# All eleven hidden slabs of the dense channel mixer with token blocks stationary and gate and up streamed together

## The chip, the cores and the metric

The program runs on one core of one Trainium2 chip. The metric is the device time of one execution in microseconds (us), lower is better. The profile names the engines PE (TensorE, matmuls), PEld (its loads of the stationary operand), DVE (VectorE), ACT (ScalarE), POOL (GpSimd) and SP (SyncE, which issues the weight transfers).

## The reference, cut to what matters

256 tokens of width 1024 go through two layers. Each layer is a mixer of four branches and then a channel mixer: dense in layer 0, two of eight experts in layer 1. The change touches the dense channel mixer alone:

```
def swiglu(h, w_gate, w_up, w_down):
    return (jax.nn.silu(h @ w_gate) * (h @ w_up)) @ w_down

h = rmsnorm(x, ln_ffn_g[0])                    # (256, 1024)
x = x + swiglu(h, dense_w_gate[0], dense_w_up[0], dense_w_down[0])   # 1024 -> 2816 -> 1024
```

Everything is float32. The kernel splits each float32 operand into a high part (float32r) and a low part (the rest), and makes a product of three matmuls: high by high, high by low, low by high.

## The kernel before

**Weights come as a stream of units.** A unit is 128 partitions by 2048 float32 (1 MB). SP loads unit s into one of six slots of `raw`; ACT copies it to `w_hi` (`split_hi`, L337), DVE writes `raw - w_hi` over the unit in place (`split_lo`, L345; the names `w_lo_mix` and `w_lo_moe` are views of `raw`). PE waits for `hi_ready` and `lo_ready` of the unit. A slot comes free by `unit_used`, which PE raises when it has done with a unit. Both ACT and DVE walk the stream in order: `ahead(s)` on either engine splits unit s + 2, and where these calls stand between the other work of the engine is written out by hand.

**The dense stage** has 11 slabs of 256 hidden channels, and three units for each: gate, up, and the down rows of the slab. Its first unit is `base`; slab i of 1 to 10 has gate unit s = base + 2 + 3(i - 1), up unit s + 1, and unit s + 2 is the down unit of slab i - 1. PE's work on slab i is called a step here.

**Slab 0** keeps h stationary, one block of 128 tokens at a time (`slab0`): each matmul streams 512 columns, 256 of gate and 256 of up (`two_units`). The result has tokens on partitions. ACT takes silu of the first 256 columns, DVE multiplies by the last 256, PE turns the product by four transposes (`turn_slab0`, L1600), and ACT and DVE split it from PSUM into `pair_hi` and `pair_lo`, the stationary operand of the down product. For PE the gap between the two blocks is filled by `turn_x`.

**Slabs 1 to 10** keep the weights stationary (`project`): 48 matmuls of 256 columns (all tokens) for gate into one bank, 48 for up into another. The result has hidden channels on partitions, so nothing is turned. A step on PE is: gate, up, then the down product of the slab before (`down`, 24 matmuls of 512 columns). On ACT a step is `ahead(s)`, the high copy of the product of the slab before, `ahead(s + 1)`, silu of the new gate, `ahead(s + 2)`; on DVE `ahead(s)`, the low part, `ahead(s + 1)`, `ahead(s + 2)`, the new product.

**The end of the stage** is written out on PE: after the up half of slab 10 come the down product of slab 9 for token block 0 (12 matmuls), of slab 10 for block 0 (12, raises `sum0_done`), of slab 9 for block 1 (12), and of slab 10 for block 1 in two parts of 6, with `turn_x(2, 0)` (L1374, eight transposes of the normed tokens of the next mixer) between them. `sum0_done` starts the chain update of x, norm, scaling, at whose end `turn_x(2, 0)` can run.

The expert stage of layer 1 (L1746 and around) already has the scheme of slab 0 for one block of 128 rows.

Of the kernel before, what the change touches and what calls it, by code (L numbers as in the profile page):

```python
# [111 lines left out]
def trunk(nc, x, small, tables, layer_weights, gains, stream1, stream2, out):  # L112
    ctx = ExitStack()
    with ctx:
# [136 lines left out]
        slab0_done = sem("slab0_done")  # L251
        slab0_turned = sem("slab0_turned")
# [229 lines left out]
        def _(act):  # L482
# [178 lines left out]
            def dense():  # L661
                base = MIX_UNITS

                def silu0(b):

                    if b == 0:
                        act.wait_ge(slab0_done, 1)
                    else:
                        act.wait_ge(unit_used, base + 2)
                    nc.scalar.activation(gate_buf[:, 0, b * 256:(b + 1) * 256], bank[2 * b][:, 0:256],  # L670
                                         ACT.Silu).then_inc(silu0_ready if b == 0 else silu_ready, 1)

# [3 lines left out]
                silu0(0)  # L676
                ahead(base)
                ahead(base + 1)
                silu0(1)

                def step(j, more=0, slab0=False):
                    i = 1 + j
                    s = base + 2 + 3 * j
                    ahead(s, more)
                    if slab0:
                        act.wait_ge(slab0_turned, 1)
                        copy(pair_hi[0][:, 0:512], bank[0][:, :]).then_inc(act_hi_ready, 1)
                    else:
                        act.wait_ge(act_ready, at(i, (2, more[1]) if more else 0))
                        copy(pair_hi[j][:, 0:512], gate_buf[:, j, :]).then_inc(act_hi_ready, 1)  # L690
                    ahead(s + 1, more)
                    act.wait_ge(unit_used, at(s + 1, more))
                    nc.scalar.activation(gate_buf[:, i % 2, :], bank[i % 2][:, :],
                                         ACT.Silu).then_inc(silu_ready, 1)
                    ahead(s + 2, more)
# [110 lines left out]
        def _(dve):  # L806
# [253 lines left out]
            def dense():  # L1060
# [6 lines left out]
                def product(parity, n, used):  # L1067

                    dve.wait_ge(silu_ready, n)
                    dve.wait_ge(unit_used, used)  # L1070
                    tt(gate_buf[:, parity, :], gate_buf[:, parity, :], bank[2 + parity][:, :],
                       ALU.mult).then_inc(act_ready, 1)

                def split_product(parity, n):
                    dve.wait_ge(act_hi_ready, n)
                    low(pair_lo[parity][:, 0:512], gate_buf[:, parity, :],
                        pair_hi[parity][:, 0:512]).then_inc(act_lo_ready, 1)

                def product0(b):

                    dve.wait_ge(silu0_ready if b == 0 else silu_ready, 1)
                    part = gate_buf[:, 0, b * 256:(b + 1) * 256]
                    tt(part, part, bank[2 * b][:, 256:512], ALU.mult).then_inc(act0_ready if b == 0 else act_ready, 1)

                def step(j, more=0, slab0=False):
                    i = 1 + j
                    s = base + 2 + 3 * j
# [17 lines left out]
                with dve.Fori(1, (SLABS - 1) // 2) as it:  # L1105
                    for j in range(2):
                        step(j, (6, it))
# [807 lines left out]
```

## Time and profile before

| | us |
|---|---|
| median of three runs | 1532.78 (1529.87 to 1533.74) |
| the profiled execution | 1531.25 |
| its span | 1528.6 |
| PE busy | 1480.4 (97%) |
| DVE busy | 1102.9 (72%) |
| ACT busy | 916.2 (60%) |
| dense stage, about 283 to 471 us of the span | 188 |

The profile is of one execution; 2.65 us of its time lie outside the span. A matmul's row shows its start and its own duration; matmuls are pipelined, so what one costs is the distance from its start to the next start. "Idle before" is counted from the modelled end of the work before it.

### The profile page before, as it was taken

Reading aid. Unit: us, or ns where it says so; the run is one execution under the profiler, and the core shown is the slowest. Engines: PE = TensorE matmul, PEld = TensorE weight load, DVE = VectorE, ACT = ScalarE, POOL = GpSimd, SP = SyncE. Lnnn points to the kernel's source line nnn. Section 1 sums busy time; section 2 is a strip of 40 time slices with the busy share of each in tenths; the row PEclk is TensorE's granted clock in tenths of the full one; section 3 lists DMA queues with packets and bytes.
Section 4 is the critical chain, followed back from the end, with each engine's and each line's share of the span. In section 5 each row is a group of like instructions: output and inputs, shape, how many; then the busy total and the mean of one; then the engine's idle time right before and its main releaser. Section 6 shows DMA issues by size and latency. Waiting matters only on the chain.

```text
span 1528.6 us, 21267 instructions
## 1 busy us (share of the span) xinstructions
PE 1480.4 (97%) x7806; PEld 1264.9 (83%) x7806; DVE 1102.9 (72%) x1005; ACT 916.2 (60%) x928; POOL 36.3 (2%) x49
## 2 busy tenths in 40 slices
PE   6999999999999999999699999999999999999996
PEld 5998888899998998888678888888888888888884
DVE  4575665654445667555688988888888898988996
ACT  5544334643336544343577877777777787877773
POOL 0000000000000000000010000000000000000100
PEclk9999999999999999999699999999999999999999
DMA  7544546566665535454599999999999999999981
GB/s 276 184 147 154 219 171 234 188 221 209 209 224 178 175 144 194 166 186 172 234 372 402 387 391 362 403 364 389 385 368 396 368 398 378 366 400 364 400 340 41
DMA packets 61799, 426.55 MB, mean 279 GB/s; under 512 B 6897, under 2 KB 6897, under 8 KB 12721
## 3 DMA queue, kind: packets, MB, share of 16 engines
q1 hardware_dynamic: 55584, 402.99, 69.3%
q0 software_dynamic: 5872, 21.76, 3.6%
q10 hardware_dynamic: 288, 1.05, 0.2%
q8 instruction: 38, 0.62, 0.2%
q14 instruction: 17, 0.13, 0.0%
HBM read 411.61 MB, written 14.16 MB: 279 GB/s over the span
## 4 chain that ended last, share of the span: by engine, by line
PE 94%; DVE 3%; ACT 2%; issue 1%; DMA 1%; DVEq 0%; SPq 0%; ACTq 0%
PE bank L1337 91%; DVE w_lo_mix L345 1%; PE bank L1746 1%; ACT w_hi L337 1%; DMA raw<-stream 1%; PE bank L1700 0%; PE bank L1419 0%; ACT merged L517 0%; ACT h_hi L484 0%; PE bank L1661 0%; PE bank L1506 0%; DVE xs L816 0%; PE bank L1374 0%; DVE route L816 0%; ACT merged L484 0%
## 5 line engine op out<-in xcount | busy, mean ns | idle before, releaser
L345 DVE TENSOR_TENSOR w_lo_mix<-raw,w_hi 128x2048 fp32r<-128x2048 f32 (+1 forms) x287 | 597.7, 2107 | 218.1 <-ACT w_hi L337 218.0
L337 ACT ACTIVATE w_hi<-raw 128x2048 fp32r<-128x2048 f32 (+1 forms) x407 | 722.1, 1811 | 2.8 <-DMA raw<-stream 1.9
L1337 PE MATMUL bank<-w_hi,pair_hi 128*128 128x512 f32 x920 | 367.9, 400 | 0.0
L1337 PE MATMUL bank<-w_hi,pair_lo 128*128 128x512 f32 x920 | 360.3, 392 | 0.0
L345 DVE TENSOR_TENSOR w_lo_moe<-raw,w_hi 128x2048 fp32r<-128x2048 f32 x120 | 271.5, 2284 | 0.0
L1337 PE MATMUL bank<-w_lo_mix,pair_hi 128*128 128x512 f32 x604 | 236.4, 391 | 0.0
L1337 PE MATMUL bank<-h_hi,w_hi 128*128 128x256 f32 x736 | 209.6, 285 | 1.3 <-DVE w_lo_mix L345 1.3
L1337 PE MATMUL bank<-h_lo,w_hi 128*128 128x256 f32 x736 | 208.2, 283 | 0.0
L1337 PE MATMUL bank<-h_hi,w_lo_mix 128*128 128x256 f32 x736 | 208.2, 283 | 0.0
L1337 PEld LDWEIGHTS bank<-w_hi,pair_lo 128*128 128x128 f32 x920 | 173.3, 188 | 37.1
L1337 PEld LDWEIGHTS bank<-w_hi,pair_hi 128*128 128x128 f32 x920 | 173.5, 189 | 32.6
L1337 PE MATMUL bank<-w_hi,h_hi 128*128 128x512 f32 x368 | 146.6, 398 | 7.1 <-DVE h_lo L824 5.0
L1337 PE MATMUL bank<-w_lo_mix,h_hi 128*128 128x512 f32 x368 | 144.2, 392 | 0.0
L1337 PE MATMUL bank<-w_hi,h_lo 128*128 128x512 f32 x368 | 144.1, 391 | 0.0
L1337 PEld LDWEIGHTS bank<-h_hi,w_hi 128*128 128x128 f32 x736 | 141.1, 192 | 3.3 <-ACT w_hi L337 1.7
L1337 PEld LDWEIGHTS bank<-h_lo,w_hi 128*128 128x128 f32 x736 | 141.2, 192 | 0.4
L1337 PEld LDWEIGHTS bank<-h_hi,w_lo_mix 128*128 128x128 f32 x736 | 141.2, 192 | 0.0
L1337 PE MATMUL bank<-w_hi,act_hi 128*128 128x512 f32 x352 | 137.2, 390 | 3.2 <-DVE act_lo L816 3.2
L1337 PE MATMUL bank<-w_hi,act_lo 128*128 128x512 f32 x352 | 137.0, 389 | 0.0
L1337 PEld LDWEIGHTS bank<-w_lo_mix,pair_hi 128*128 128x128 f32 x604 | 114.2, 189 | 21.7
L1337 PE MATMUL bank<-w_lo_moe,pair_hi 128*128 128x512 f32 x316 | 123.2, 390 | 0.0
L484 ACT ACTIVATE act_hi<-bank 128x256 fp32r<-128x256 f32 x88 | 33.8, 384 | 132.8 <-PE bank L1746 132.8
(167 smaller groups left out, 1310.0 us busy)
## 6 DMA issues: line engine op xcount, KB each, us to landing
raw<-stream SPq DMA_DIRECT2D x383, 1024.0 KB, 5.2
slot_rows<-slot_buf POOLq DMA_DIRECT2D x14, 512.0 KB, 6.8
slot_buf<-slot_rows POOLq DMA_DIRECT2D x7, 512.0 KB, 9.4
y_rows<-merged POOLq DMA_DIRECT2D x7, 512.0 KB, 4.7
weights_small<-layer_weights POOLq DMA_DIRECT2D x2, 768.0 KB, 7.1
xs<-x SPq DMA_DIRECT2D x2, 512.0 KB, 7.0
weights_small<-gains POOLq DMA_DIRECT2D x2, 512.0 KB, 6.1
out<-merged ACTq DMA_DIRECT2D x2, 512.0 KB, 2.7
```

Source lines behind the costliest of these rows:

```text
L337: last = nc.scalar.activation(w_hi[:, start:start + cols.stop - cols.start], raw_of(s)[:, cols], ACT.Copy)
L345: last = nc.vector.tensor_tensor(lo_of(s)[:, cols], raw_of(s)[:, cols], w_hi[:, start:start + cols.stop - cols.start].bitcast(F32), ALU.su ...
L484: return nc.scalar.activation(dst, src, ACT.Copy, scale=scale)
L1337: return nc.tensor.matmul(dst, lhs_t, rhs, start=start, stop=stop)
L1746: last = nc.tensor.transpose(bank[2][:, f * P:(f + 1) * P], gate_flat[:, f * P:(f + 1) * P], ident)
```

## The change

The scheme of slab 0 is used for all slabs. `slab0` becomes `slab(i, s, b)`, which waits for both units s and s + 1 at its start; `turn_slab0` becomes `turn_slab(p, n)`. A step on PE is now `turn`: block 0 of slab i, the four transposes of slab i - 1, block 1 of slab i; then the down product of slab i - 1 as before. Gate and up units are given back together at the end of block 1. Slab i takes the two banks 2p and 2p + 1 (p = i mod 2), one for each block, and the transposes write into bank 2p.

ACT takes silu in two parts of 256 columns and the high copy from PSUM; DVE multiplies in two parts and takes the low part from PSUM. Their loops now begin with slab 1. At the end of the stage `turn_slab(0, SLABS)` stands behind the down product of slab 9 for block 0, and the down product of slab 9 for block 1 is cut into two parts, one ahead of the sum of block 0 and one behind it.

```diff
 # PE
-                def step(j, more=0):
-                    i = 1 + j
-                    s = base + 2 + 3 * j
-                    if more or j:
-                        pe.wait_ge(act_ready, at(i - 1, (2, more[1]) if more else 0))
-                    project(s, bank[i % 2][:, :], more=more)
-                    if not more and j == 0:
-                        turn_slab0()
-                    project(s + 1, bank[2 + i % 2][:, :], more=more)
+                def slab(i, s, b, more=0):
+                    await_split(s + 1, more)
+                    for k in range(DC):
+                        if not more and i == 0:
+                            await_h(1, b, k)
+                        last = mm3(bank[2 * (i % 2) + b][:, :].rearrange("p (j c) -> p j c", j=2),
+                                   h_part(k, b * P, P), two_units(s, k), k == 0, k == DC - 1)
+                    if b == 0:
+                        last.then_inc(slab_half_done, 1)
+                    else:
+                        last.then_inc(unit_used, 2)
+                def turn(i, s, n, more=0):
+                    slab(i, s, 0, more)
+                    turn_slab((i - 1) % 2, n)
+                    slab(i, s, 1, more)
...
                 down(late + 7, 1, SLABS - 1, 0)
+                turn_slab(0, SLABS)
+                down(late + 7, 1, SLABS - 1, 1, parts=(0,))
                 down(late + 8, 0, SLABS, 0, complete=True).then_inc(sum0_done, 1)
-                down(late + 7, 1, SLABS - 1, 1).then_inc(unit_used, 1)
+                down(late + 7, 1, SLABS - 1, 1, parts=(1,)).then_inc(unit_used, 1)
                 down(late + 8, 0, SLABS, 1, complete=True, parts=(0,))
                 turn_x(2, 0)
                 down(late + 8, 0, SLABS, 1, complete=True, parts=(1,)).then_inc(unit_used, 1)
 # ACT
-                step(0, slab0=True)
-                step(1)
-                with act.Fori(1, (SLABS - 1) // 2) as it:
+                with act.Fori(0, (SLABS - 1) // 2) as it:
                     for j in range(2):
-                        step(j, (6, it))
-                act.wait_ge(act_ready, SLABS)
-                copy(pair_hi[0][:, 0:512], gate_buf[:, 0, :]).then_inc(act_hi_ready, 1)
+                        i = 1 + j
+                        s = base + 2 + 3 * j
+                        more, slabs = (6, it), (2, it)
+                        ahead(s, more)
+                        silu(i % 2, at(i + 1, slabs), at(s + 2, more), 0)
+                        slab_hi(j, at(i, slabs))
+                        ahead(s + 1, more)
+                        silu(i % 2, at(i + 1, slabs), at(s + 2, more), 1)
+                        ahead(s + 2, more)
+                slab_hi(0, SLABS)
                 ahead(base + DENSE_UNITS - 1)
 # DVE
+                        ahead(s, more)
+                        product(i % 2, at(i + 1, slabs), 0)
+                        slab_lo(j, at(i, slabs))
+                        ahead(s + 1, more)
+                        product(i % 2, at(i + 1, slabs), 1)
+                        ahead(s + 2, more)
+                slab_lo(0, SLABS)
                 ahead(base + DENSE_UNITS - 1)
```

How the order moves, at the places of which the prediction speaks. In these rows a name ahead of the arrow is what is written, names behind it what is read; an x and a number mean that many in a row.

PE, in the first step behind slab 0, around the transposes of slab 0. Before, at the end of the gate half of slab 1:

```order
L1337 MATMUL bank<-h_lo,w_hi 128x256
L1337 MATMUL bank<-h_hi,w_lo_mix 128x256
L1600 MATMUL bank<-vec,gate_buf 128x128 x4
L1337 MATMUL bank<-h_hi,w_hi 128x256
L1337 MATMUL bank<-h_lo,w_hi 128x256
```

Now, between the two blocks of slab 1:

```order
L1315 MATMUL bank<-w_hi,h_hi 128x512
L1315 MATMUL bank<-w_lo_mix,h_hi 128x512
L1315 MATMUL bank<-w_hi,h_lo 128x512
L1581 MATMUL bank<-vec,gate_buf 128x128 x4
L1315 MATMUL bank<-w_hi,h_hi 128x512
```

The 96 matmuls of 256 columns of a slab have become 48 of 512, and the four transposes, which stood in one step of ten, stand in each, and once more ahead of the last down products.

DVE, from the last product of slab 10 to the first update of x for the next mixer (`xs`). Before:

```order
L345 TENSOR_TENSOR w_lo_mix<-raw,w_hi 128x2048
L1069 REGISTER_ALU
L816 TENSOR_TENSOR gate_buf<-gate_buf,bank 128x512
L1105 REGISTER_ALU
L1105 COMPARE_AND_BRANCH
L816 TENSOR_TENSOR pair_lo<-gate_buf,pair_hi 128x512
L345 TENSOR_TENSOR w_lo_mix<-raw,w_hi 128x2048
L816 TENSOR_TENSOR xs<-xs,bank 128x512 x2
```

Now:

```order
L809 TENSOR_TENSOR gate_buf<-gate_buf,bank 128x256
L343 REGISTER_ALU
L345 TENSOR_TENSOR w_lo_mix<-raw,w_hi 128x2048
L1076 REGISTER_ALU
L1076 COMPARE_AND_BRANCH
L809 TENSOR_TENSOR pair_lo<-bank,pair_hi 128x512
L345 TENSOR_TENSOR w_lo_mix<-raw,w_hi 128x2048
L809 TENSOR_TENSOR xs<-xs,bank 128x512 x2
```

The low part of a weight unit that stood ahead of the last product now stands between the last product and the low part of slab 10 (`pair_lo`).

ACT, the same place, from the last silu (`gate_buf`) on. Before:

```order
L693 ACTIVATE gate_buf<-bank 128x512
L335 REGISTER_ALU
L337 ACTIVATE w_hi<-raw 128x2048
L699 REGISTER_ALU
L699 COMPARE_AND_BRANCH
L484 ACTIVATE pair_hi<-gate_buf 128x512
L337 ACTIVATE w_hi<-raw 128x2048
```

Now:

```order
L669 REGISTER_ALU
L670 ACTIVATE gate_buf<-bank 128x256
L337 ACTIVATE w_hi<-raw 128x2048
L685 REGISTER_ALU
L685 COMPARE_AND_BRANCH
L484 ACTIVATE pair_hi<-bank 128x512
L337 ACTIVATE w_hi<-raw 128x2048
```

The split of a unit still stands between silu and the high copy; but silu now follows the last matmul of the slab, where it followed the gate half, one half earlier.

## Rows read from the trace of the kernel before

**Rows 1.** The page: the chain that ended last, share of the span by engine.

```profile
PE 94%; DVE 3%; ACT 2%; issue 1%; DMA 1%; DVEq 0%; SPq 0%; ACTq 0%
```

**Rows 2.** Busy time by stretch (window, length, each engine's busy, clock, DMA share, GB/s): dense stage.

```profile
283.00:471.00 188.00, 186.02 (x1279) 173.04 (x1278) 94.42 (x80) 84.16 (x85) 5.82 (x11) 1.00 0.63 213
```

**Rows 3.** Timeline (start, us, engine, line, operation): last of slab 0, start of slab 1.

```profile
291.40 4.49 DVE L345 TENSOR_TENSOR w_lo_mix<-raw,w_hi 128x2048 fp32r<-128x2048 f32 x2 [1.38 <-ACT w_hi L337]
...
292.17 0.39 PE L1337 MATMUL bank<-w_hi,h_lo 128*128 128x512 f32 x1
293.84 0.36 PE L1337 MATMUL bank<-h_hi,w_hi 128*128 128x256 f32 x1 [1.28 <-DVE w_lo_mix L345]
```

**Rows 4.** Timeline of PE: 256-column matmuls of slab 1's gate, transposes of slab 0, up.

```profile
294.27 0.28 PE L1337 MATMUL bank<-h_hi,w_hi 128*128 128x256 f32 x1
...
299.55 0.28 PE L1337 MATMUL bank<-h_hi,w_lo_mix 128*128 128x256 f32 x1
299.67 0.60 PE L1600 MATMUL bank<-vec,gate_buf 128*128 128x128 f32 x4
...
300.46 0.28 PE L1337 MATMUL bank<-h_hi,w_hi 128*128 128x256 f32 x1
```

**Rows 5.** Timeline of PE, end of the stage, and DVE's first update of x.

```profile
458.68 0.40 PE L1337 MATMUL bank<-w_hi,pair_hi 128*128 128x512 f32 x1
...
463.92 0.39 PE L1337 MATMUL bank<-w_hi,pair_lo 128*128 128x512 f32 x1
...
464.36 1.28 DVE L816 TENSOR_TENSOR xs<-xs,bank 128x512 f32<-128x512 f32 x2
...
468.00 0.39 PE L1337 MATMUL bank<-w_hi,pair_lo 128*128 128x512 f32 x1
468.55 1.27 PE L1374 MATMUL bank<-vec,merged 128*128 128x128 f32 x8 [0.16 <-ACT merged L484]
```

**Rows 6.** Timeline in the expert stage: transposes between 512-column matmuls; silu after its slab.

```profile
1000.70 0.38 PE L1746 MATMUL bank<-vec,gate_buf 128*128 128x128 f32 x2
1000.84 0.48 PE L1337 MATMUL bank<-w_hi,pair_hi 128*128 128x512 f32 x1
...
1002.31 0.39 PE L1337 MATMUL bank<-w_hi,pair_hi 128*128 128x512 f32 x1
...
1003.67 0.39 PE L1337 MATMUL bank<-w_hi,act_hi 128*128 128x512 f32 x1
...
1003.87 0.38 ACT L732 ACTIVATE gate_buf<-bank 128x256 f32<-128x256 f32 x1 [0.56 <-PE bank L1337]
```

**Rows 7.** Timeline of ACT and DVE around slab 0: silu, split, copies from PSUM.

```profile
293.07 0.37 ACT L670 ACTIVATE gate_buf<-bank 128x256 f32<-128x256 f32 x1
293.33 1.91 ACT L337 ACTIVATE w_hi<-raw 128x2048 fp32r<-128x2048 f32 x1
300.31 0.60 ACT L484 ACTIVATE pair_hi<-bank 128x512 fp32r<-128x512 f32 x1 [5.07 <-PE bank L1600]
...
300.94 0.69 DVE L816 TENSOR_TENSOR pair_lo<-bank,pair_hi 128x512 fp32r<-128x512 f32 x1 [2.51 <-ACT pair_hi L484]
```

**Rows 8.** Timeline of PE at the start of the program, idle before and low-clock spacing.

```profile
15.43 0.77 PE L1337 MATMUL bank<-w_hi,h_hi 128*128 128x512 f32 x1 [3.42 <-DVE h_lo L824]
16.00 0.63 PE L1337 MATMUL bank<-w_lo_mix,h_hi 128*128 128x512 f32 x1
...
18.98 0.51 PE L1337 MATMUL bank<-w_hi,h_lo 128*128 128x512 f32 x1
```

**Rows 9.** Clock after PE's idle: one window (clock third from the right), two restarts.

```profile
732.00:733.00 1.00, 0.00 (x0) 0.00 (x0) 0.33 (x2) 0.43 (x3) 0.00 (x0) 0.81 0.83 352
...
735.06 3.65 PE L1661 MATMUL bank<-vec,merged 128*128 128x128 f32 x16 [4.93 <-ACT merged L484]
...
1515.11 0.49 PE L1337 MATMUL bank<-pair_hi,onehot_t 128*128 128x512 f32 x1 [2.76 <-DVE pair_lo L816]
```

**Rows 10.** The page: transfers of weight units (count, size, median us to landing).

```profile
raw<-stream SPq DMA_DIRECT2D x383, 1024.0 KB, 5.2
```

More of the change, by code:

```diff
@@ L1065, in dense @@
                     turned_lo(1, b, V_FFN_G)
[L1067 to L1074, printed above, removed]
-                    dve.wait_ge(act_hi_ready, n)
-                    low(pair_lo[parity][:, 0:512], gate_buf[:, parity, :],
-                        pair_hi[parity][:, 0:512]).then_inc(act_lo_ready, 1)
@@ L1079, in product0 @@
[L1079 to L1087, printed above, removed]
-                    count = (2, more[1]) if more else 0
-                    ahead(s, more)
-                    if slab0:
-                        dve.wait_ge(act_hi_ready, 1)
-                        low(pair_lo[0][:, 0:512], bank[0][:, :], pair_hi[0][:, 0:512]).then_inc(act_lo_ready, 1)
-                    else:
-                        split_product(j, at(i, count))
-                    ahead(s + 1, more)
-                    ahead(s + 2, more)
-                    product(i % 2, at(i + 1, count), at(s + 2, more))
@@ L1099, in dense, with product, slab_lo @@
-                product0(0)
+                def product(p, n, b):
+                    dve.wait_ge(silu0_ready if b == 0 else silu_ready, n)
+                    part = gate_buf[:, p, b * 256:(b + 1) * 256]
+                    tt(part, part, bank[2 * p + b][:, 256:512],
+                       ALU.mult).then_inc(act0_ready if b == 0 else act_ready, 1)
+                def slab_lo(p, n):
+                    dve.wait_ge(act_hi_ready, n)
+                    low(pair_lo[p][:, 0:512], bank[2 * p][:, :], pair_hi[p][:, 0:512]).then_inc(act_lo_ready, 1)
@@ L1100, in dense @@
+                product(0, 1, 0)
                 ahead(base)
                 ahead(base + 1)
-                product0(1)
-                step(0, slab0=True)
-                step(1)
-                with dve.Fori(1, (SLABS - 1) // 2) as it:
+                product(0, 1, 1)
+                with dve.Fori(0, (SLABS - 1) // 2) as it:
                     for j in range(2):
-                        step(j, (6, it))
-                split_product(0, SLABS)
+                        i = 1 + j
+                        s = base + 2 + 3 * j
+                        more, slabs = (6, it), (2, it)
+                        ahead(s, more)
[4 more added lines that the diff above has]
+                        ahead(s + 2, more)
@@ L1613, in down @@
                     return last
[L1615 to L1624 removed]
+                def turn(i, s, n, more=0):
+                    slab(i, s, 0, more)
+                    turn_slab((i - 1) % 2, n)
+                    slab(i, s, 1, more)
+                slab(0, base, 0)
+                turn_x(1, 1)
+                slab(0, base, 1)
+                for i in range(1, 3):
+                    s = base + 2 + 3 * (i - 1)
+                    turn(i, s, i)
                     for b in range(TB):
[L1626 removed]
+                        last = down(s + 2, (i - 1) % 2, i, b, i == 1)
                     last.then_inc(unit_used, 1)
[L1629 to L1633 removed]
                 rounds = (SLABS - 1) // 2
                 with pe.Fori(1, rounds - 1) as it:
[L1636 to L1637 removed]
+                    for i in range(1, 3):
+                        s = base + 2 + 3 * (i - 1)
+                        turn(i, s, at(i, (2, it)), (6, it))
+                        for b in range(TB):
+                            last = down(s + 2, (i - 1) % 2, at(i, (2, it)), b, False, (6, it))
+                        last.then_inc(unit_used, 1)
                 late = base + 6 * (rounds - 1)
[L1639 to L1641 removed]
+                turn(1, late + 2, SLABS - 2)
                 for b in range(TB):
```

68 lines of the change are left out of this document (18 added, 50 removed).

## The prediction, made before the changed kernel was run

> **What bounds the kernel now.** I read the chain of waits on the page first: it runs over PE for 94% of the span [rows 1]. In the dense stage PE is busy 186.0 of 188 us at full clock, while DVE (94 us), ACT (84 us) and the transfers (share 0.63) have room [rows 2]. So here an edit is worth what it changes in the distance between PE's starts, plus every wait that it puts in front of PE. The timeline then gave the few places where PE does wait: at the start of slab 1, and at the end of the stage. The expert stage and the mixer of layer 1 hang on PE's progress and on given-back units, not on a fixed time, so I carry any shift of the dense stage to the end one for one.
>
> **Term 1: the matmuls of slabs 1 to 10.** 256-column matmuls start 0.120 us apart (294.27 to 299.55 in 44 steps) [rows 4], 512-column ones 0.2267 us apart (463.92 to 468.00 in 18 steps) [rows 5]. A slab's 96 small ones take 11.52 us, the 48 wide ones 10.88 us: 0.64 us less, 6.4 us for ten slabs. The streamed columns are the same; what goes is 13 ns for each pair, the fixed part of one matmul.
> A rule of the Trainium skill speaks against most of this gain. "TensorE: Matmul & The Clock Gate", section "Wait — 56ns, not 53.3ns?", has back-to-back starts at full clock at columns / 2.4 GHz plus about 2.5 ns. By it a pair would save 2.5 ns, a slab 0.12 us, and ten slabs 1.2 us instead of 6.4, an estimate from that page. The trace disagrees: its spacing leaves 13 ns over columns / 2.4 GHz at either width.
>
> **Term 2: the transposes.** Four more for each of ten slabs (slab 0's are there already). Between 256-column matmuls four cost 0.43 us: the third matmul after 300.02 starts at 300.46, where 0.120 us steps from 299.67 would have put it at 300.03 [rows 4]. Between 512-column ones two cost 0.25 us: the seventh start behind them is 1002.31, against 1000.70 + 6 x 0.2267 = 2.06 [rows 6]. Each transpose adds about 0.11 us and the change of shape some 0.03. Four make 0.43 to 0.50; I take 0.46, nearer to the row with four. Nine of the ten new groups lie in the steps of slabs 2 to 10, one in the end below. Steps: 9 x 0.46 = 4.1 us, plus 0.03 for slab 0's group in its new place. Terms 1 and 2 over the steps: -6.4 + 4.1 = **-2.3 us**. A step goes from 16.96 (11.52 + 24 x 0.2267) to about 16.78.
>
> **Term 3: the start of slab 1.** PE issued slab 0's last matmul at 292.17 and started slab 1 at 293.84, released by the low part of its gate unit [rows 3]. DVE made that of gate and up in one run, 291.40 to 295.89; the first ended at about 293.70, so PE follows by 0.14. `slab` waits for both units, since each matmul streams both. Nothing ahead of that point moves, so PE starts at 295.89 + 0.14 = 296.03: **+2.2 us**. Nothing covers it: before, the gate half did. It can't gain. The high end would be the same wait plus a loop entry on DVE, which stands behind these two splits, so I give it none.
>
> **Term 4: the end of the stage.** Let T be the time at which PE could issue behind the last matmul of slab 10 (458.68 before [rows 5]). Before: 42 matmuls (9.52 us) and a wait of 0.35 us, `turn_x` at T + 9.87. Now:
> - silu's second part at T + 0.20 (in the expert stage it follows the slab by 1003.87 - 1003.67 [rows 6]); the split of the first mixer unit 0.26 behind it, T + 0.46 to T + 2.37 [rows 7]; its low part on DVE T + 2.40 to about T + 4.70 (two took 4.49 [rows 3]).
> - PE: 12 matmuls to T + 2.72, the transposes to T + 3.18, 6 matmuls to T + 4.54. The high copy follows the first transpose by 0.64 (299.67, 300.31), so T + 3.36 to 3.96. It is on time; but `pair_lo` stands on DVE behind the low part of the mixer unit: T + 4.60 to 5.29 (0.69 [rows 7]). PE restarts at T + 5.43 and loses 0.07 on the first spacing: **a wait of 0.96**. In the kernel before, that unit was split while PE was in slab 10.
> - The last matmul of block 0's sum starts at T + 5.50 + 11 x 0.2267 = 7.99. Update of x 0.44 later (463.92, 464.36), and 4.19 from there to `turn_x` (464.36, 468.55) [rows 5]: T + 12.62. DVE and ACT are done with the next unit by then (T + 8.1 on DVE). PE has only 6 + 6 matmuls to fill this with where it had 18: it runs dry at T + 10.94 and **waits 1.68** instead of 0.35.
> Sum 12.62 - 9.87 = **+2.75 us**: 0.46 transposes, 0.96, 1.33. Bounds: 1.8 if the low part of the mixer unit slipped in ahead (no wait in front of `pair_lo`), 3.2 if the transposes cost 0.5 and the restarts 0.2 each.
>
> **Term 5: the clock.** Term 3 stretches PE's idle from 1.28 to about 3.46 us. Rows on both sides: an idle of 2.76 us late in the program was followed by full spacing, one of 4.93 us was not, and there the granted clock had fallen to the lower level, 1.2 GHz, some 2.5 us into the idle (0.81 in the window 732 to 733) [rows 9]. 3.46 lies past those 2.5 us, so I take it that it falls. Price: behind the idle of 3.42 us at the start of the program, nine matmuls started about 0.426 us apart (16.00 to 18.98 in 7 steps) before the spacing became short [rows 8]: 9 x 0.20 = **+1.8 us**. Bounds 0 (it holds) and about 2.5 (twelve such).
> The Trainium skill, same page, section "What's actually happening", says of this gate that "the default state is throttled, and activity releases the throttle"; by it a longer idle is what to fear here, and the rows agree.
>
> **What costs nothing, and its cover.** The margin inside a step is what I looked at longest. From a slab's last issue E, silu E + 0.20, split of the next up unit E + 0.46 to 2.37, low part to E + 4.70, PE can have it at E + 4.84; it wants it behind 24 down matmuls at E + 5.44. Cover 0.60 us. If it goes, each microsecond is lost nine times. The product of a slab is ready at E + 1.1 and turned at E + 10.9; its high and low copies (0.60, 0.69) are ready some 2 us behind the transposes, and used 5.4 behind them. Gate units are given back one half (5.4 us) later; SP waits for that with the transfer of the unit six on, and behind it all later ones queue, but the split of that unit comes 11 us later than its release, and a transfer takes about 5.2 us [rows 10]. The smaller silu and product parts (0.37, 0.41 each, twice) lie on engines that are half idle.
>
> **Sum.** -2.3 + 2.2 + 2.75 + 1.8 = +4.45 us. Against the profile's own 1531.25 that is 1535.7; the median of the runs is 1.5 above it, so 1532.78 + 4.45 = **1537.2 us** (+0.29%). A measurement of this kernel can tell about 0.3% (4.6 us) from no change, so this sits at the upper edge of "the same".
>
> **The rivals.**
> - *The clock holds* (the 2.76 us idle speaks for it, the early fall at 732.6 against it): 1532.78 + 2.65 = 1535.4.
> - *The cover of 0.60 is gone* and PE waits at every slab: the place is the start of slabs 2 to 10, the mechanism DVE's low part of the up unit behind ACT's split behind silu. It decides from a chain longer than E + 5.3, say a late PSUM release, a gap at the loop's back edge or a late transfer. With 0.5 us a step, 9 x 0.5 = 4.5 on top: 1541.7, slower. For it: three engines in series with 0.6 to spare. Against it: each link has a row, and splits ran back to back over the loop edge before.
> - *The ends are cheap*: DVE and ACT run through the end without the wait of 0.96, and the clock holds: -2.3 + 2.2 + 1.8 = +1.7, 1534.5.
> - *A real gain*: the transposes hide and both ends are covered, -6.4 + 0.3 + 2.2, 1528.9. The two transposes in the expert stage cost their 0.25 in the open, so I give it little. It is also the best that could come out, and still hardly past 0.3%.
> - *By the page's fixed cost* of term 1 the change would give +5.2 more than my sum, 1542.4; two rows speak against it.
>
> **Chances.** Forecast (clock falls) 0.50, clock holds 0.24, cover gone 0.12, cheap ends 0.09, real gain 0.03, fixed cost 0.02. Within 0.3%: 0.3 of the forecast's 0.50, all of the second and fourth, and a little of the rest, 0.65. Slower by more: 0.2 of the forecast's 0.50, and the cover and fixed-cost cases but for their mild ends, 0.33. Faster by more: 0.02, the real gain with a lucky scatter on top. The range of 1531 to 1541.5 takes in the first, second and fourth with the bounds of their terms and the scatter of the runs, and the milder half of the cover case.
>
> **What would show it.** Spacing 0.2267 in the new slabs and 16.8 us from slab to slab; four transposes costing 0.46; an idle of about 3.5 us ahead of slab 1, then spacing of 0.43 for some 3 to 4 us; one wait of about 1 us for `pair_lo` and one of about 1.7 us for `turn_x` at the end, 12.6 us behind slab 10. It would be wrong with a wait at the start of each slab, with no low clock, or if the expert stage took up part of the shift.

## The result, and the profile after

| | before | after |
|---|---|---|
| median of 17 runs each, taken together, us | 1531.02 (1529.66 to 1534.81) | 1534.81 (1532.72 to 1537.9) |
| ratio of the runs, 95% interval | | 1.002 (1.0014 to 1.0027) |
| the profiled execution, us | 1531.25 | 1534.85 |
| its span, us | 1528.6 | 1532.9 |

The changed kernel is slower by 3.8 us in the medians, 3.6 us between the two profiled executions. The size, 0.2%, is small, but the interval leaves out "no change": seventeen runs of each kernel tell 0.1% apart.

The page of after, first its busy times, then the chain that ended last:

```profile
PE 1480.8 (97%) x7366; PEld 1244.5 (81%) x7366; DVE 1105.8 (72%) x1015; ACT 917.9 (60%) x938; POOL 36.3 (2%) x49
...
PE 93%; DVE 3%; ACT 2%; issue 1%; DMA 1%; DVEq 0%; SPq 0%; ACTq 0%
```

The chain has one point less of PE than in [rows 1]: what was added is mostly waiting. The same stretch as in [rows 2], and three short ones behind PE's restart at slab 1 (columns as there; the clock is the third number from the right):

```profile
283.00:471.00 188.00, 183.25 (x824) 150.70 (x824) 95.72 (x81) 82.06 (x83) 5.83 (x11) 0.99 0.55 208
296.00:297.00 1.00, 0.68 (x2) 0.60 (x3) 1.00 (x3) 0.00 (x0) 0.00 (x0) 0.81 1.01 426
...
299.00:300.00 1.00, 1.00 (x3) 0.72 (x3) 0.00 (x0) 0.00 (x0) 0.00 (x0) 0.50 0.43 180
300.00:301.00 1.00, 1.00 (x6) 0.80 (x5) 0.00 (x0) 0.00 (x0) 0.00 (x0) 0.98 0.00 0
```

PE has a third fewer matmuls there (824 for 1279) and is busy 2.8 us less. The clock fell to its lower level, 1.2 GHz, behind the restart and was back at 2.4 GHz at about 300. The timeline of PE there, answering to [rows 3, 8], and then one step further the transposes, answering to [rows 4]:

```profile
292.46 0.39 PE L1315 MATMUL bank<-w_hi,h_lo 128*128 128x512 f32 x1
296.32 0.49 PE L1315 MATMUL bank<-w_hi,h_hi 128*128 128x512 f32 x1 [3.46 <-DVE w_lo_mix L345]
296.62 0.61 PE L1315 MATMUL bank<-w_lo_mix,h_hi 128*128 128x512 f32 x1
...
299.59 0.61 PE L1315 MATMUL bank<-w_hi,h_lo 128*128 128x512 f32 x1
300.01 0.41 PE L1315 MATMUL bank<-w_hi,h_hi 128*128 128x512 f32 x1
...
303.49 0.60 PE L1581 MATMUL bank<-vec,gate_buf 128*128 128x128 f32 x4
303.84 0.48 PE L1315 MATMUL bank<-w_hi,h_hi 128*128 128x512 f32 x1
...
320.31 0.60 PE L1581 MATMUL bank<-vec,gate_buf 128*128 128x128 f32 x4
```

Ahead of slab 1 PE stands 3.46 us. From 296.32 to 300.01 it makes nine starts in 3.69 us where full clock takes 9 x 0.2267 = 2.04. From the transposes of one slab to the next are 16.8 us (303.49, 320.31, and so to 454.73), with no wait in front of any of slabs 2 to 10.

The end of the stage in the same profile, PE, ACT and DVE in the order of their starts; T, the time at which PE could issue behind slab 10, is 460.64:

```profile
460.84 0.38 ACT L670 ACTIVATE gate_buf<-bank 128x256 f32<-128x256 f32 x1 [3.06 <-PE bank L1315]
...
463.06 2.29 DVE L345 TENSOR_TENSOR w_lo_mix<-raw,w_hi 128x2048 fp32r<-128x2048 f32 x1 [1.38 <-ACT w_hi L337]
...
463.36 0.60 PE L1581 MATMUL bank<-vec,gate_buf 128*128 128x128 f32 x4
...
464.00 0.60 ACT L484 ACTIVATE pair_hi<-bank 128x512 fp32r<-128x512 f32 x1 [0.97 <-PE bank L1581]
...
465.27 0.68 DVE L809 TENSOR_TENSOR pair_lo<-bank,pair_hi 128x512 fp32r<-128x512 f32 x1
...
466.10 0.47 PE L1315 MATMUL bank<-w_hi,pair_hi 128*128 128x512 f32 x1 [0.74 <-DVE pair_lo L809]
...
469.14 1.28 DVE L809 TENSOR_TENSOR xs<-xs,bank 128x512 f32<-128x512 f32 x2 [0.42 <-PE bank L1315]
...
473.33 1.27 PE L1352 MATMUL bank<-vec,merged 128*128 128x128 f32 x8 [1.51 <-ACT merged L484]
```

`pair_lo` follows directly on the low part of the mixer unit (463.06 + 2.29, then 465.27), though its input is there at 464.60. PE restarts at T + 5.46, and `turn_x` (L1352) comes at T + 12.69, where it came at T + 9.87 before [rows 5].

For what follows I use one yardstick: the distance from the first matmul of the second token block of slab 0 to the `turn_x` at the end. Before it is 286.86 to 468.55, 181.69 us; after, 287.12 to 473.33, **186.21: +4.52 us**. From there to the router's transposes are 266.51 and 266.49 us, so the shift is carried on.

### The profile page after: what moved, and what is told of

The parts are those of the page before. It is cut to its first block, busy times and chain, and to the rows that moved or that the text cites. A ratio compares the mean times of both kernels' runs of the same rounds, so it can differ in the third digit from the quotient of the medians.

```text
span 1532.9 us, 20421 instructions
## 1 busy us (share of the span) xinstructions
PE 1480.8 (97%) x7366; PEld 1244.5 (81%) x7366; DVE 1105.8 (72%) x1015; ACT 917.9 (60%) x938; POOL 36.3 (2%) x49
## 4 chain that ended last, share of the span: by engine, by line
PE 93%; DVE 3%; ACT 2%; issue 1%; DMA 1%; DVEq 0%; SPq 0%; ACTq 0%
PE bank L1315 90%; DVE w_lo_mix L345 1%; PE bank L1725 1%; ACT w_hi L337 1%; DMA raw<-stream 1%; PE bank L1679 0%; PE bank L1397 0%; ACT h_hi L484 0%; PE bank L1581 0%; ACT merged L517 0%; PE bank L1484 0%; DVE xs L809 0%; PE bank L1352 0%; ACT merged L484 0%; DVE route L809 0%
## 5 line engine op out<-in xcount | busy, mean ns | idle before, releaser
L1315 PE MATMUL bank<-w_hi,h_hi 128*128 128x512 f32 x528 | 210.8, 399 | 10.5 <-DVE h_lo L817 5.3
L1315 PE MATMUL bank<-w_hi,h_lo 128*128 128x512 f32 x528 | 207.2, 392 | 0.0
L1315 PE MATMUL bank<-w_lo_mix,h_hi 128*128 128x512 f32 x528 | 207.1, 392 | 0.0
L1315 PEld LDWEIGHTS bank<-w_hi,h_hi 128*128 128x128 f32 x528 | 100.1, 189 | 37.8 <-issue 14.1
L1315 PE MATMUL bank<-h_hi,w_hi 128*128 128x256 f32 x416 | 119.0, 286 | 0.0
L1315 PE MATMUL bank<-h_lo,w_hi 128*128 128x256 f32 x416 | 117.7, 283 | 0.0
L1315 PE MATMUL bank<-h_hi,w_lo_mix 128*128 128x256 f32 x416 | 117.7, 283 | 0.0
L1315 PEld LDWEIGHTS bank<-w_hi,h_lo 128*128 128x128 f32 x528 | 99.9, 189 | 21.4
L1315 PEld LDWEIGHTS bank<-w_lo_mix,h_hi 128*128 128x128 f32 x528 | 100.1, 190 | 19.8
```

Source lines behind the costliest of these rows:

```text
L1315: return nc.tensor.matmul(dst, lhs_t, rhs, start=start, stop=stop)
```

## The experiments

They ran in three lots with the kernel before beside each; ratios are to it. "Distance" is the one just defined.

**1. `entry_warm`: the clock alone.** Twelve matmuls on data at hand, into an unused bank, fill part of PE's idle ahead of slab 1.

```diff
                 slab(0, base, 1)
+                for n in range(12):
+                    mm(bank[7][:, :].rearrange("p (j c) -> p j c", j=2),
+                       h_hi[:, 0, 0:P], h_hi[:, 0:2, :], True, True)
                 for i in range(1, 3):
```

> The changed kernel, with 12 extra matmuls of 512 columns on PE behind slab 0 (h by h into bank 7, which nobody reads and the first down product overwrites). They wait for nothing and take 12 x 0.2267 = 2.72 us, so they lie inside the idle of 3.46 us ahead of slab 1, which stays bound by DVE's low part of the up unit. Theory (the long idle costs a wait of 2.2 us AND a fall of the clock of 1.65 us): slab 1 starts at the same time as in the changed kernel (3.86 us behind slab 0's last start), and its first matmuls are spaced 0.227 instead of 0.427, so this kernel is 1.6 us faster than the changed one: about 2.2 to 2.6 us slower than the kernel before (ratio 1.0015). Rival (the low clock comes from something else, such as the wide pattern itself starting): no change against the changed kernel, about 3.8 us slower than before, spacing 0.427 still there.

Timeline of PE of `entry_warm`:

```profile
292.50 2.88 PE L1315 MATMUL bank<-h_hi 128*128 128x512 f32 x12
296.17 0.47 PE L1315 MATMUL bank<-w_hi,h_hi 128*128 128x512 f32 x1 [0.79 <-DVE w_lo_mix L345]
296.48 0.40 PE L1315 MATMUL bank<-w_lo_mix,h_hi 128*128 128x512 f32 x1
```

Slab 1 starts when it did, released by the same operation, but at full spacing from the first. The distance is 184.58, 1.63 us less than after. So the low clock behind the idle costs 1.6 us, apart from the wait. The median did not show it, 1534.96 (ratio 1.0015, 1.0006 to 1.0024): the runs fall into two groups, 1532.36 to 1533.03 and 1534.96 to 1535.7, and six of eleven are in the upper one. Group against group the gain is there, 1.8 and 2.1 us; the groups are taken up behind the experiments.

**2. `entry_early`: the wait at slab 1.** The splits of slab 1's two units go ahead of work that has time: the gate unit's ahead of the norm on ACT and behind the norm of block 1 on DVE, the up unit's ahead of silu and product of slab 0.

```diff
 # ACT
+                ahead(base)
                 for b in range(TB):
                     norm(1, b)
                     turned_hi(1, b, V_FFN_G)
-                silu(0, 1, base + 2, 0)
-                ahead(base)
                 ahead(base + 1)
+                silu(0, 1, base + 2, 0)
 # DVE
                     norm(1, b)
+                    if b == 1:
+                        ahead(base)
                     turned_lo(1, b, V_FFN_G)
...
-                product(0, 1, 0)
-                ahead(base)
                 ahead(base + 1)
+                product(0, 1, 0)
```

> The changed kernel, with slab 1's units split earlier: ACT makes the high part of the gate unit ahead of the norm of token block 0 (it idles 2.65 us there) and that of the up unit ahead of the first silu; DVE makes the low part of the gate unit behind the norm of block 1 (it idles 2.4 us there) and that of the up unit ahead of the first product. Theory: the low part of the up unit is done at about 5.7 us behind the start of slab 0's second block instead of 9.05, no wait is left ahead of slab 1, the clock stays at the upper level: the wait of 3.5 us and the 1.65 us of low clock go, 5.1 us less than the changed kernel, so 1.3 us faster than the kernel before (which has a wait of 1.3 to 1.5 us here itself). Rival (the splits placed early delay the norm chain or slab 0, since both engines are on the chain there): half of it or less comes out, and PE's idle ahead of slab 0's second block grows from 0.54.

Measured: 1531.15 (1528.88 to 1531.79), ratio 0.9991 (0.9982 to 1.0). PE runs from slab 0 into slab 1 without a gap, the distance is 180.82: 5.39 us less than after, and 0.87 less than the kernel before has. The entry was the larger half of the loss. It takes back more than the change had cost there, as the 1.28 us idle of the kernel before is gone too.

**3. `end_early`: the end rearranged, a miss.** The last round of both loops is written out, the copies from PSUM of slab 10 go ahead of the split of the mixer unit, and PE turns slab 10 after 6 rather than 12 matmuls.

```diff
 # ACT and DVE, last step
                     silu(i % 2, at(i + 1, slabs), at(s + 2, more), 1)
+                    if last:
+                        slab_hi(0, SLABS)
                     ahead(s + 2, more)
 # PE
-                down(late + 7, 1, SLABS - 1, 0)
+                down(late + 7, 1, SLABS - 1, 0, parts=(0,))
                 turn_slab(0, SLABS)
-                down(late + 7, 1, SLABS - 1, 1, parts=(0,))
+                down(late + 7, 1, SLABS - 1, 0, parts=(1,))
                 down(late + 8, 0, SLABS, 0, complete=True).then_inc(sum0_done, 1)
-                down(late + 7, 1, SLABS - 1, 1, parts=(1,)).then_inc(unit_used, 1)
+                down(late + 7, 1, SLABS - 1, 1).then_inc(unit_used, 1)
```

> The changed kernel, with the end of the dense stage rearranged: ACT and DVE split slab 10's product ahead of the first mixer unit, PE turns it behind 6 matmuls instead of 12, and the down product of slab 9 for block 1 stands whole behind the sum of block 0 again. Theory (term 4: the end costs 0.96 + 1.33 + 0.46 by the order alone): first transposes 1.4 us behind slab 10's last start, a wait of about 0.3 for the low part, turn_x about 10.7 us behind slab 10 instead of 12.7: 2.0 us less than the changed kernel, 1.8 slower than the kernel before. Rival (the mixer of layer 1 waits for its units anyway, so time won here is lost there, since the first mixer unit is now split later): nothing comes out by the end.

Measured: 1538.58 (1536.82 to 1539.24), ratio 1.004 (1.0027 to 1.0054): not a gain but a further loss. DVE, then PE, of `end_early`:

```profile
463.35 4.49 DVE L345 TENSOR_TENSOR w_lo_mix<-raw,w_hi 128x2048 fp32r<-128x2048 f32 x2 [1.11 <-ACT w_hi L337]
467.76 1.27 DVE L816 TENSOR_TENSOR xs<-xs,bank 128x512 f32<-128x512 f32 x2
```

```profile
471.94 1.89 PE L1366 MATMUL bank<-vec,merged 128*128 128x128 f32 x8 [2.47 <-ACT merged L484]
473.48 0.78 PE L1329 MATMUL bank<-w_hi,pair_hi 128*128 128x512 f32 x1
474.06 0.63 PE L1329 MATMUL bank<-w_lo_mix,pair_hi 128*128 128x512 f32 x1
```

`pair_lo` was early, as meant. But both mixer units' low parts then ran back to back, 4.49 us, right where block 0's sum was finished, and the update of x stood behind them. PE waited 2.47 us for `turn_x`, and now the clock fell there: eight transposes took 1.89 us, where they took 1.27 before [rows 5]. The theory had looked at one operation that waited in DVE's queue and not at what its move would leave standing ahead of the next.

The distance is 184.93, 1.28 less than after, but the new end has no part in that. Nothing ahead of slab 1 was changed, PE stood idle there for as long as in after, and yet in this execution the clock held:

```profile
296.19 0.47 PE L1329 MATMUL bank<-w_hi,h_hi 128*128 128x512 f32 x1 [3.48 <-DVE w_lo_mix L345]
296.50 0.39 PE L1329 MATMUL bank<-w_lo_mix,h_hi 128*128 128x512 f32 x1
...
301.76 0.60 PE L1595 MATMUL bank<-vec,gate_buf 128*128 128x128 f32 x4
```

The 24 matmuls ahead of the transposes took 5.57 us, where they took 7.17 in after (296.32 to 303.49), 1.60 less. Without this piece of luck the new end reaches `turn_x` 0.32 us later than after. The low clock behind `turn_x` then costs 1.5 us up to the router (267.97 for 266.49), and this execution has the long router section of which more is said below.

**4. `both_ends`: 2 and 3 together.**

> Both rearrangements together. Theory (the terms add): 5.1 + 2.0 = 7.1 us less than the changed kernel, about 3.3 us faster than the kernel before (ratio 0.998). Rival (a shift of the dense stage is partly taken up behind it): less than the sum of the two runs.

Measured: 1533.2 (1530.64 to 1533.85), ratio 1.0005 (0.9996 to 1.0014), distance 181.15: 5.06 less than after, of which the entry alone gives 5.39. The end's rearrangement costs 0.33 us there, as much as it did in `end_early`; PE waits 2.51 us for `turn_x`, and the clock falls again. Of `both_ends`, `turn_x`, and two windows behind it:

```profile
468.15 1.27 PE L1367 MATMUL bank<-vec,merged 128*128 128x128 f32 x8 [2.51 <-ACT merged L484]
```

```profile
468.00:469.00 1.00, 0.85 (x6) 0.66 (x7) 0.00 (x0) 1.00 (x4) 0.00 (x0) 1.00 0.28 115
...
470.00:471.00 1.00, 1.00 (x4) 0.71 (x4) 1.00 (x5) 0.80 (x4) 0.00 (x0) 0.50 0.00 0
```

**5. `turn_twice`: what a transpose costs.** Each group of four is issued twice.

```diff
-                    for b in range(TB):
+                    for b in [n % TB for n in range(2 * TB)]:
```

> The changed kernel with every group of four transposes done twice (the same result written again), 44 more. Theory (transposes cost PE their spacing in the open, 0.107 us each): 44 x 0.107 = 4.7 us more than the changed kernel, a step of 17.2 us instead of 16.8, about 8.5 us slower than the kernel before. Rival (they hide behind the loads and matmuls around them and only the change of shape costs): under 1 us more.

Timeline of PE of `turn_twice`, at the start of slab 1 and at the first transposes:

```profile
295.98 0.76 PE L1315 MATMUL bank<-w_hi,h_hi 128*128 128x512 f32 x1 [3.51 <-DVE w_lo_mix L345]
296.54 0.63 PE L1315 MATMUL bank<-w_lo_mix,h_hi 128*128 128x512 f32 x1
...
304.21 1.03 PE L1581 MATMUL bank<-vec,gate_buf 128*128 128x128 f32 x8
```

Measured: 1538.59 (1537.8 to 1539.73), ratio 1.0043 (1.0028 to 1.0059). A step takes 17.21 us instead of 16.80: 0.41 for four more, 0.102 each. The distance grows by 5.13 us against after: 44 more transposes make 4.5 (44 x 0.102), the wait for `pair_lo` is 0.41 shorter (0.33 for 0.74), and the low clock at slab 1 lasted longer in this execution, 1.06 (24 matmuls in 8.23 us for 7.17). The transposes do not hide; the rival by which they would is out.

**6. `cover_eaten`: the cover inside a step.** Three small copies on ACT ahead of the split of the next up unit; they delay it by 1.34 us (328.74 to 330.08).

```diff
                         silu(i % 2, at(i + 1, slabs), at(s + 2, more), 1)
+                        for n in range(3):
+                            copy(act_hi[:, :], mask).then_inc(spun, 1)
+                            act.wait_ge(spun, at(3 * j + n + 1, (6, it)))
                         ahead(s + 2, more)
```

> The changed kernel with three extra copies of 256 columns on ACT in each step, one after the other with a wait for each, ahead of the split of the next up unit; they write a buffer that is not in use. They delay that split by some 1.4 us (D). Theory (the cover ahead of each slab is 0.60 us, as read from the trace of before): PE waits D - 0.6 = 0.8 us ahead of each of slabs 2 to 10, and the end of the stage is D later: 9 x 0.8 + 1.4 = 8.6 us more than the changed kernel. Rival (the cover is wider, because the split needs less time than I gave it): less than half of it, and no wait ahead of the slabs.

ACT and DVE, then PE, of `cover_eaten`, in one step:

```profile
328.74 1.31 ACT L485 ACTIVATE act_hi<-vec 128x256 fp32r<-128x256 f32 x3
...
330.08 3.72 ACT L338 ACTIVATE w_hi<-raw 128x2048 fp32r<-128x2048 f32 x2
...
332.03 4.49 DVE L346 TENSOR_TENSOR w_lo_mix<-raw,w_hi 128x2048 fp32r<-128x2048 f32 x2 [2.73 <-ACT w_hi L338]
...
334.47 0.47 PE L1319 MATMUL bank<-w_hi,h_hi 128*128 128x512 f32 x1 [0.61 <-DVE w_lo_mix L346]
```

Measured: 1544.86 (1543.56 to 1547.93), ratio 1.0083 (1.0068 to 1.0098). PE could have started the slab at 333.70 and does at 334.47, 0.77 later. So 1.34 - 0.77 = 0.57 us was the cover in this step, where I had worked out 0.60. With it gone every step pays, as the second rival said: the step goes from 16.80 to 17.73 us, the wait of 0.8 and the slower spacing behind each restart. Of the 10.8 us by which the distance grows, nine steps make 8.3; 1.35 lie at the end (a wait of 2.09 for `pair_lo` instead of 0.74), and 1.1 is the low clock at slab 1, again longer in this execution (24 matmuls in 8.30 us). The rival of a wider cover is out.

**7. `ends_reordered`: what was wrong in 3 and 4 put right.** Both edits, and DVE makes the low part of the second mixer unit behind the norm of block 0.

```diff
 # DVE, end of the dense stage, on top of both_ends
-                ahead(base + DENSE_UNITS - 1)
 # DVE, start of the mixer
                     norm(2 * layer, b)
...
+                    elif b == 0:
+                        ahead(u0 - 1)
                     turned_lo(2 * layer, b, V_MIX_G + DC * layer)
```

> Both rearrangements, and on DVE the low part of the second mixer unit behind the norm of block 0 instead of ahead of the update of x. Theory (in the kernels with the rearranged end, DVE's two low parts in a row, 4.5 us, stood ahead of the update of x and made one wait of 2.5 us ahead of turn_x, in which the clock fell): the update of x starts 0.44 us behind the last matmul of block 0's sum, turn_x about 2.3 us earlier than in the run with both, PE's idle ahead of it is 0.5 instead of 2.5, the clock holds, and from turn_x to the router the time is 266.5 us again and not 268.0. That is 3.8 us less than the run with both, 7.3 less than the changed kernel, about 3 us faster than the kernel before (ratio 0.998). Rival (the mixer of layer 1 wants the first two units early): the time from turn_x to the router stays at 268.

Measured: median 1527.8 (1527.13 to 1530.08 over eight runs), ratio 0.9976 (0.9965 to 0.9986). One more execution, the profiled one, took 4831.67 us; it is left out and its profile isn't read. So the kernel was run again for a trace:

> The same kernel as in the run ends_reordered, for a trace of an undisturbed execution (the profiled one of that run took 4831 us with every matmul slowed, which tells nothing of the change). Theory: no wait ahead of slab 1; turn_x about 178.9 us behind the start of slab 0's second block (186.2 in the changed kernel, 181.7 in the kernel before), PE's idle ahead of it about 0.5; the router 266.5 us behind turn_x. Rival: 268 there.

Measured: 1528.66 (1527.17 to 1529.88), ratio 0.9977 (0.9968 to 0.9987). Timeline of DVE of `ends_reordered_2`, then `turn_x` on PE:

```profile
457.85 0.69 DVE L816 TENSOR_TENSOR pair_lo<-bank,pair_hi 128x512 fp32r<-128x512 f32 x1 [1.60 <-ACT pair_hi L484]
459.65 2.29 DVE L345 TENSOR_TENSOR w_lo_mix<-raw,w_hi 128x2048 fp32r<-128x2048 f32 x1 [1.11 <-ACT w_hi L337]
461.86 1.28 DVE L816 TENSOR_TENSOR xs<-xs,bank 128x512 f32<-128x512 f32 x2
...
465.41 2.28 DVE L345 TENSOR_TENSOR w_lo_mix<-raw,w_hi 128x2048 fp32r<-128x2048 f32 x1
```

```profile
466.30 1.27 PE L1368 MATMUL bank<-vec,merged 128*128 128x128 f32 x8 [0.53 <-ACT merged L484]
```

The update of x starts on time, the second low part lies behind the norm, PE waits 0.53 us, and the clock stays up. The distance is 179.24, and from `turn_x` to the router are 266.43 us, so the rival of 268 is out. This version is 0.23% faster than the kernel before, and "no change" lies outside the interval.

**8. `before_entry_early`: is it the scheme, or the order?** The kernel before, with the edit of experiment 2 alone.

> The kernel before, with the same earlier splits of slab 1's units and nothing else. Theory (the entry wait belongs to the order of the splits, not to the scheme): its wait of 1.28 us ahead of slab 1 goes, 1.4 us faster than the kernel before (ratio 0.9991), which is as fast as the changed kernel with the same edit. Rival (the kernel before gains nothing, the new scheme is what gains): ratio 1.000.

Measured, in one lot with `ends_reordered`: 1530.88 (1528.46 to 1532.4), ratio 0.9991 (0.9982 to 1.0), distance 180.16; slab 1 follows without a gap, and the wait ahead of `turn_x` is 0.15. Against it the new scheme with its ends in order is 0.92 us shorter by distance, and by the runs' groups 1527.48 against about 1528.9, and 1530.05 against 1531.2. So of the 2.45 us of distance by which `ends_reordered_2` beats the kernel before (181.69 to 179.24), 1.53 is the order at the entry, which either scheme can have; the wide slabs, with an end that suits them, are worth about a microsecond.

**9. `end_split_later`: half of experiment 3.** The copies ahead of the split on ACT and DVE, with PE's order as in the changed kernel.

> The changed kernel with one edit: on ACT and DVE the split of slab 10's product stands ahead of that of the first mixer unit; PE's order is kept. Theory (DVE's queue decides the end: what stands ahead of the update of x delays it): the wait of 0.74 for pair_lo falls to about 0.3, but DVE's two low parts in a row, 4.5 us, now begin later and end 10.3 us behind slab 10, so the update of x starts at 10.2 instead of 8.5 and turn_x at 14.4 instead of 12.7; PE's idle ahead of it is 3.5 to 4 us and the clock falls there: 1.7 + 1.6 = 3.3 us more than the changed kernel. Rival (the wait for pair_lo is what costs, as term 4 has it first): 0.7 us less than the changed kernel.

DVE, then PE, of `end_split_later`:

```profile
466.07 4.49 DVE L345 TENSOR_TENSOR w_lo_mix<-raw,w_hi 128x2048 fp32r<-128x2048 f32 x2 [1.11 <-ACT w_hi L337]
470.48 1.27 DVE L816 TENSOR_TENSOR xs<-xs,bank 128x512 f32<-128x512 f32 x2
```

```profile
474.66 1.97 PE L1366 MATMUL bank<-vec,merged 128*128 128x128 f32 x8 [3.85 <-ACT merged L484]
```

Measured: 1538.97 (1537.89 to 1541.04), ratio 1.0052 (1.0035 to 1.0068). The wait for `pair_lo` goes, the two low parts in a row take its place, and the wait for `turn_x` grows from 1.51 to 3.85 us, with a low clock behind it. The distance is 187.68, 1.47 more than after, and 1.68 more when the clock at slab 1 is taken out (24 matmuls in 6.96 us for 7.17); I had expected 1.7. That settles what went wrong in 3: it is DVE's queue, not PE's order.

## Where the prediction was right, and the step that failed

**Terms 1 and 2** held. A step is 72 wide matmuls, 16.32 us, and 0.48 for the transposes: 16.80, forecast 16.78. From the start of slab 1 to T after takes 164.32 us; without the 1.65 of the clock that is 162.67, against 164.84 before: **-2.2**, forecast -2.3. The price of 0.102 for one more transpose in `turn_twice` bears out the reading from rows 4 and 6, and the rival that hid them falls. With a fixed part of 13 ns for each matmul the sum is met to 0.1 us; with the 2.5 ns that the Trainium skill has ("TensorE: Matmul & The Clock Gate", "Wait — 56ns, not 53.3ns?") it would have been 5.2 off, so the trace does not agree with it for these matmuls.

**Term 3** held to 0.01: slab 1 stands 3.86 us behind the last start of slab 0, where it stood 1.67, **+2.19**, forecast +2.2. `entry_early` shows that this order of DVE's work was the cause.

**Term 4**: `turn_x` at T + 12.69, **+2.82**, forecast +2.75. Both of its waits are there, 0.74 for `pair_lo` and 1.51 for `turn_x` by the idle column; counted from the last issue, as I had counted 0.96 and 1.68, they are 0.91 and 1.67. `end_split_later` shows by its reverse that the two mixer units' low parts are what the end hangs on.

**Term 5**: nine starts at the low level, **1.65 us**, forecast 1.8: I took 0.20 for each, and it was 3.69 - 2.04 = 1.65, 0.18 each, as the first two steps (0.30 and 0.41) are shorter than the rest. My price came from the spacing of [rows 8] alone; the profile's clock column shows 1.00 in that stretch (16 to 19). In after the same spacing of 0.427 stands beside a clock of 0.50, so the reading was right. `entry_warm` measures the same thing by taking it away, 1.63.

It is no constant, though, and that the size came out so close is luck. Four more profiled kernels do the same work up to slab 1 and leave PE idle ahead of it for 3.47 to 3.51 us. The 24 matmuls behind it took 5.57 us in `end_early`, as in `entry_warm` (296.17 to 301.74), so the clock did not fall; 6.96 in `end_split_later`; 7.17 in after; 8.23 in `turn_twice` and 8.30 in `cover_eaten`. One and the same idle cost 0, 1.4, 1.6, 2.7 and 2.7 us. That the clock falls was the likelier outcome, not a certain one.

The runs say the same. Of the 17 of after three come at a mean clock of 0.990, in 1532.72 to 1532.81, where `entry_warm`, without the fall, has its lower group. In those three the clock probably held: they lie 2.3 us over the mean of the lower group of before (nine of the 17 runs, 1530.5), near the 2.65 that I gave the rival "the clock holds". Ten lie at 1534.15 to 1535.07 (clock 0.988 and 0.989) and four at 1536.43 to 1537.9 (0.984 and 0.985); the profiled run is one of the ten, and by their clocks the four had the fall at slab 1 and a long router section (below) as well. None of the eleven runs of `entry_warm` has a clock of 0.988 or 0.989, which speaks against chance in its trace. Against its two groups (means 1532.8 and 1535.3) these two of after (1534.6 and 1537.4) are 1.8 and 2.1 us slower.

**The cover** was 0.57 for my 0.60, and no step waited. "Real gain", "cheap ends" and the fixed cost by the page are out by the same rows.

**The sum** was +4.45, the trace has +4.52 at `turn_x` and +4.3 in the spans; the medians of the runs have +3.8. The medians depend on how many runs fall in which group: eight of the 17 of before are in the upper one (mean 1533.1), four of after. Like against like the difference is 4.1 and 4.3 us, from 1530.5 to 1534.6 and from 1533.1 to 1537.4. The clock's term, which varies between 0 and 2.7, is in that sum with a single draw.

**What failed is the step from the sum to the chances**, at the sentence "a measurement of this kernel can tell about 0.3% (4.6 us) from no change". I had only three runs to see, spread over 3.9 us, and took their spread for the precision of a comparison. The spread is mostly two groups of runs that lie 2.9 us apart (in one lot of 27 runs of before: 13 of 1529.85 to 1530.66, 14 of 1532.21 to 1533.68), tight in themselves. With 17 runs a side the interval is 0.13% wide. The sum of 4.45 had both ends of its bounds well above nothing, so the forecast was a small real loss; yet 0.65 went to "within 0.3%". What came is indeed inside 0.3% by its size, 0.2%, and still a clear slowdown, with an interval of 0.14 to 0.27%. The bound should have been about 0.1%, and "slower" the likeliest by far.

**The predicted time**, 1537.2, is 2.4 too high for the same reason: 1.76 us of it is the median of three runs, 1532.78, a run of the upper group, where 17 give 1531.02; the rest is 4.45 for 3.8.

**Where the two groups come from.** In all eleven profiles, of whatever kernel, the stretch from the router's 16 transposes to its matmuls on `route` takes either 10.8 to 11.1 us or 13.9, nothing between. Timeline of PE there of after (its run: 1534.85), then of `entry_warm` (1535.28, the upper group):

```profile
739.82 3.65 PE L1640 MATMUL bank<-vec,merged 128*128 128x128 f32 x16 [4.93 <-ACT merged L484]
743.26 2.10 PE L1315 MATMUL bank<-vec,gate_buf 128*128 128x8 f32 x16
745.21 1.93 PE L1315 MATMUL bank<-vec,weights_small 128*128 128x8 f32 x16
750.73 2.27 PE L1315 MATMUL bank<-route,weights_small 128*128 128x8 f32 x10 [3.59 <-DVE route L809]
```

```profile
738.18 3.65 PE L1642 MATMUL bank<-vec,merged 128*128 128x128 f32 x16 [4.93 <-ACT merged L484]
741.62 3.42 PE L1315 MATMUL bank<-vec,gate_buf 128*128 128x8 f32 x16
744.89 3.56 PE L1315 MATMUL bank<-vec,weights_small 128*128 128x8 f32 x16
752.05 2.28 PE L1315 MATMUL bank<-route,weights_small 128*128 128x8 f32 x10 [3.59 <-DVE route L809]
```

The same instructions behind the same idle of 4.93 us: in one run PE's clock is back at 2.4 GHz during the small matmuls (1.00 from 744 to 747), in the other it is not (0.50 from 737 to 757), and the section is 3 us longer (13.87 against 10.91). That these two lengths are the two groups is an inference: they lie as far apart, and the upper group has the lower mean clock (0.986 and 0.987 in the lot of 27 runs, 0.989 and 0.990 in the lower), but each kernel has one profile, from one of its groups. What decides it stays open. If it is what parts the runs of one kernel, the order of the program alone does not decide.

## What to carry to other kernels

When an edit makes PE wait for two units where one did, price not the wait alone but also the clock behind it, and look on DVE for what is queued ahead of the operation waited for. Moving one operation forward in such a queue only helps if what it leaves behind does not meet the next urgent one; here the same early copies went with a wait of 2.51 us at the end (`both_ends`) or one of 0.53 (`ends_reordered_2`), by where one low part of 2.29 us stood. What an idle costs by the clock is to be read from several executions: a difference of 1 to 2 us between two single traces can be the clock at another place, as it was in `end_early`. And before calling a small sum "no change", look at what the spread of the runs is made of: two tight groups are told apart far better than their total range suggests.

## What I had not expected of the hardware

**An idle's length alone does not tell whether the clock falls, nor what the fall costs.** The same idle of 3.46 to 3.51 us ahead of slab 1, behind the same work, came with three outcomes. In `turn_twice` the granted clock fell about 1 us ahead of PE's restart (0.95 in the window 294 to 295, 0.50 in the next), in after just behind it (0.81 in 296 to 297), and in `end_early` it stayed at 1.00. Shorter ones went either way too: idles of 2.47 and 2.51 us ahead of `turn_x` in `end_early` and `both_ends` were followed by a low clock, one of 2.76 us late in the kernel before was not [rows 9], and neither was the one of 1.51 in after. The two of about 2.5 were followed by eight transposes of 128 columns, the one of 2.76 by matmuls of 512 columns; whether that matters wasn't tried, and with the same idle going both ways at slab 1 it need not be the reason. In `both_ends` the transposes still ran at full clock and the fall came behind them, during the first wide matmuls. The Trainium skill, "TensorE: Matmul & The Clock Gate", section "What's actually happening", has the throttled clock as the state without activity. The falls behind idle PE, such as the one of `turn_twice`, agree with that in kind.

**One stretch of a program in two lengths.** 10.9 or 13.9 us in the router, by when the clock returns, is the likely source of the spread of 2 to 3 us between the two groups of runs that these kernels show.
